# A gather ring of eight slots in place of nine in a layer with expert retrieval

## The edit

The ring has eight slots in place of nine. A gather therefore waits for the slot eight before it to be free, and there is one semaphore of arrival less. The ring tile shrinks by one slot of 8 KB in each partition. What is gathered, computed and stored, and the order of the instructions on every engine, stay as they are.

```diff
@@ -49,7 +49,7 @@
 SLOT0 = [sum(N_SLOTS[:n]) for n in range(len(PEERS) + 1)]
 BATCH = 2
 BATCH0 = [s // BATCH for s in SLOT0]
-RING = 9
+RING = 8
 DIAGS = 4
 SMALL = 4
 ROWS = 5
```

## The program it belongs to

```python
def block(xb):
    q = (xb @ w_query).reshape(PEER_BLOCK, PEER_HEADS, 2, PEER_HALF)
    sc = jnp.einsum('thcd,hcnd->thcn', q, sub_keys).astype(jnp.float32)
    top_s, top_i = lax.top_k(sc, PEER_TOPK)
    ...
    idx = jnp.take_along_axis(cand_idx.reshape(PEER_BLOCK, PEER_HEADS, -1), best_j, axis=-1)
    gate = jax.nn.softmax(best_s, axis=-1)
    u = jnp.take(expert_u, idx, axis=0)
    h = jax.nn.gelu(jnp.einsum('td,thkd->thk', xb, u).astype(jnp.float32), approximate=False)
    wgt = (gate * h).astype(xb.dtype)
    return jnp.einsum('thk,thkd->td', wgt, jnp.take(expert_v, idx, axis=0))
```

## The kernel as it stood

| | us |
|---|---|
| median of 3 runs | 3305.03 (3301.8 to 3305.89) |
| profiled execution | 3303.38 |
| its span in the trace | 3300.7 |

### One profiled run, no edit

One profiled execution on the slowest core, in us unless ns is written; L12 is line 12 of the kernel. 1 busy time (PEld: TensorE's weight loads), 2 busy tenths in 40 slices (PEclk: granted clock), 3 DMA queues, 4 the chain that ended last, 5 costly groups with the idle time before them and its releaser, 6 DMA issues.

```text
span 3300.7 us, 28769 instructions
## 1 busy us (share of the span) xinstructions
PE 2633.7 (80%) x7884; PEld 1459.0 (44%) x7884; DVE 2414.2 (73%) x5518; ACT 664.5 (20%) x1986; POOL 1228.4 (37%) x1060
## 2 busy tenths in 40 slices
PE   8894988888879888887878788888888866667766
PEld 6662644444545344454445444444445422222222
DVE  1214688997677999877678988867578999867666
ACT  1201221232111222221121222221121211111111
POOL 0001343343434334443443444433343444444543
PEclk9996999999999999999999999999989988898888
DMA  5343999999999999999999999999999999999997
GB/s 171 114 94 124 397 404 415 400 420 391 420 418 420 406 405 420 420 418 420 420 395 420 417 395 419 414 420 420 420 393 419 407 373 421 421 421 412 421 422 321
DMA packets 208839, 1258.33 MB, mean 381 GB/s; under 512 B 32173, under 2 KB 39933, under 8 KB 73505
## 3 DMA queue, kind: packets, MB, share of 16 engines
q0 software_dynamic: 152064, 1107.36, 81.5%
q1 hardware_dynamic: 55416, 144.81, 12.0%
q10 hardware_dynamic: 1200, 4.33, 0.3%
HBM read 1250.73 MB, written 5.79 MB: 381 GB/s over the span
## 4 chain that ended last, share of the span: by engine, by line
DMA 33%; PE 29%; DVE 27%; issue 4%; DVEq 3%; ACT 3%; POOL 1%; SPq 0%; POOLq 0%; ACTq 0%
DMA ring<-in_uv,idx 33%; PE acc L713 15%; DVE ring L960 10%; PE pj L696 8%; DVEq L946 3%; DVE acc_v L970 3%; PE wide L889 1%; PE pj L872 1%; ACT diag L515 1%; DVE hw L965 1%; PE wide L872 1%; DVE big L1286 1%; DVE ipart L1293 1%; POOL ring L489 1%; DVE topi L1247 1%
## 5 line engine op out<-in xcount | busy, mean ns | idle before, releaser
L713 PE MATMUL acc<-ring,diag 128*128 128x512 f32 (+1 forms) x3168 | 1638.7, 661 | 595.9 <-ACT diag L515 591.8
L489 POOL DMA_INDIRECT ring<-in_uv,idx x1056 | 1228.2, 1163 | 2043.4 <-PE acc L713 1546.1
L960 DVE CUSTOM_DVE_ANT_0 ring<-ring,xb 128x1024 f32<-128x1024 f32 x1056 | 1274.2, 1224 | 441.4 <-DMA ring<-in_uv,idx 436.4
L713 PEld LDWEIGHTS acc<-ring,diag 128*128 128x128 f32 (+1 forms) x3168 | 626.9, 207 | 1440.1 <-issue 1431.7
L696 PE MATMUL pj<-xm,wring 128*128 128x256 f32 (+2 forms) x2624 | 632.3, 392 | 8.0 <-DMA wring<-in_w_a 7.4
L696 PEld LDWEIGHTS pj<-xm,wring 128*128 128x128 f32 x2624 | 501.5, 193 | 171.7 <-issue 96.7
L505 ACT ACTIVATE hgelu<-hdot 128x2 f32<-128x2 f32 x528 | 107.2, 203 | 1586.7 <-DVE hdot L960 1586.6
L515 ACT ACTIVATE diag<-ident,hw 128x128 f32<-128x128 f32 x768 | 279.4, 396 | 491.8 <-DVE hw L965 489.4
L970 DVE SCALAR_TENSOR_TENSOR acc_v<-ring,hw,acc_v 128x1024 f32<-128x1024 f32 x264 | 339.3, 1285 | 26.0 <-issue 1.3
L965 DVE TENSOR_TENSOR hw<-hgelu,gate 128x2 f32<-128x2 f32 x528 | 84.9, 161 | 92.1 <-ACT hgelu L505 70.6
L889 PE MATMUL wide<-wring,xm 128*128 128x256 f32 x512 | 119.7, 383 | 1.6 <-DVE xm L1158 1.6
(11 more groups left out here) (195 smaller groups left out, 1373.4 us busy)
## 6 DMA issues: line engine op xcount, KB each, us to landing
wring<-in_w_a SPq DMA_DIRECT2D x168, 512.0 KB, 7.9
wring<-in_w_q SPq DMA_DIRECT2D x64, 576.0 KB, 8.0
ring<-in_uv,idx POOLq DMA_INDIRECT x1056, 14.5
xm<-in_xT SPq DMA_DIRECT2D x4, 1024.0 KB, 21.7
xb<-in_x_rows SPq DMA_DIRECT2D x8, 512.0 KB, 11.5
out_y_prompt<-xb ACTq DMA_DIRECT2D x8, 512.0 KB, 8.2
att<-in_ln_g SPq DMA_DIRECT2D x4, 512.0 KB, 7.7
att<-in_ln_b SPq DMA_DIRECT2D x4, 512.0 KB, 9.8
```

The costliest lines, as they stand in the source:

```text
L489: pool.indirect_dma_start(ring[:, s % RING, :], None, uv, bass.IndirectOffsetOnAxis(ap=idx[:, n % ROWS, j:j + 1], axis=0))\
L713: k = mm(acc[0:width, c * 512:(c + 1) * 512], diag[:, r % DIAGS, 0:width], ring[:, s % RING, D + c * 512:D + (c + 1) * 512], start=(s == f ...
L960: V.tensor_tensor_reduce(u, u, x, 1.0, 0.0, ALU.mult, ALU.add, hdot[:, k, j:j + 1])\
```

## Measured

Run time stayed within half a per cent, up by 0.49%.

| | before | after |
|---|---|---|
| median, us | 3305.03 (3301.06 to 3307.08) | 3321.39 (3317.97 to 3322.15) |
| profiled execution, us | 3303.38 | 3322.15 |
| its span, us | 3300.7 | 3320.1 |

The ring of eight is slower by 16.4 us, a ratio of 1.0049 with a 95% interval of 1.0035 to 1.0064. The two profiled executions stand 18.8 us apart.

A forecast was written before the change was run, and what follows sets the result against it. Gathers were taken to bound the kernel from about 315 us on; stalls in some eleven slices, 2.5 us each, gave 28 to 55 us, taken as 32: 3305 + 32 = 3337 us, range 3311 to 3372.

The forecast's parts named there:

- the gathers bound the kernel and no work is removed: From about 315 us to the end, gathers bound at 420 to 422 GB/s; the change only takes one gather out of the queue.
- in undisturbed stretches only the landing gets shorter: Full stretches: cycle 22.4 us in place of 25.2, about 11.7 us left for the transfer, above 5.4; no time change.
- the loss comes when consumers hold slots for long: Where the queue already runs dry, slots come free late; each stall dries the queue one gather, 2.5 us, sooner.
- the consumer is the layer norm: VectorE's layer norm holds up the dots, so gathers land but slots come free late; throughput falls to 385 or 371 GB/s.
- one 39 us stretch of the chain: At VectorE's layer norm the chain stays on the engines from 1677.08 to 1716.16 us, where the next gather enters.
- eleven low slices: Some eleven of 35 gathering slices of 82.5 us hold the shortfall from 420 GB/s: 282 summed, 55 us at most.
- The sum of 32 us: One or two stalls per low slice at 2.5 us make 28 to 55 us, less what later surplus hides; taken as 32.
- eight slots might cover every stall: Strongest opposing case: dips are weight traffic, not dry queues, and time stays at 3305 us; chance of same 0.11.

The follow-up runs named there:

- the lighter top-k: Kernel before, with the mask-product look-up of chosen pairs replaced by one copy: 3285.70 us with nine slots, 3297.01 with eight.

## Looking back

### Why the prediction was right in direction and range, and wrong about the place

**The main cause.** The ring of eight costs 16.4 us. With one gather less queued, the DMA queue runs low sooner whenever consumers hold slots back, above all while VectorE also does top-k and the dots are late. At most three gathers were outstanding for 743 us in place of 336. The gathers' bandwidth bounds the stretches between, which run at 420 GB/s with nine slots and with eight, so what is lost is not made up there. With nine places in memory but GpSimd held to eight gathers ahead, the kernel took 3325.0 us against 3306.6; with that limit only in the top-k stretches 3317.3; with it only outside them 3305.8. So the top-k stretches carry about 10.8 of 18.5 us (5 to 13 by the interval).

**That the gathers bound the kernel and no work is removed: right.** The full stretches run at 420 to 422 GB/s with nine slots and with eight. The Trainium skill, page "DMA: Bandwidth & Descriptors", section "Where 436 GB/s comes from", puts the ceiling of the 16 ports at 435 GB/s; the trace comes within 3 to 4% of it. The same section has the HBM side bind transfers between HBM and SBUF, at about 358 GB/s; these gathers read HBM and ran above that, so here the measurement decides.

**That in undisturbed stretches only the landing gets shorter: right, and close in number.** The forecast was that 11.7 us would remain for a transfer in place of 14.5. The median from issue to landing became 11.9. From 1430 to 1670 us both kernels move 420 GB/s. The least, 5.4 us, is the same in both: what lies between it and the median is read here as queueing, the stock that bridges a hold-up.

**That the loss comes when consumers hold slots for long: right. That the consumer is the layer norm: not borne out.** The prediction read one 39 us stretch of the chain at a layer norm and let it stand for all dips. Of its eleven low slices only two hold that layer norm, which begins at 1677 and 2414 us; where it begins at 951 us, the slice has 418 GB/s. The window of 371 GB/s that it quoted, 2610 to 2670 us, lies in a top-k stretch; there VectorE spends 22 us on top-k and 5 on the layer norm that ends a block. Limited to eight ahead only in the stretches without top-k, three layer norms of either kind among them, the kernel lost nothing (ratio 1.0002, 0.9993 to 1.0011). At the layer norm it had quoted, the chain without a transfer grew from 39.1 to 40.3 us only. The hold-ups that count are less conspicuous: in the top-k stretches VectorE is 87 to 89% busy and a gather lies 1.7 to 3.9 us on average before its dot begins, against 0.2 to 0.9 us in the stretches between them. With 132 us of mask products left out of the top-k, and so other rows gathered, the kernel with nine slots fell to 3285.7 us, and the step to eight cost 11.3 us in place of 16.4.

**The sum of 32 us: twice what was measured.** It took eleven of the profile's slices of 82.5 us as dips, one or two stalls in each, and a whole gather of 2.5 us per stall. The measured 16.4 us are 1.5 us for each of the eleven. A whole gather per stall is the price where the queue runs empty, and at nine slots it hardly ever did: one gather alone was outstanding for 10.4 us of 2971, never none, and with eight slots for 21.7 us. The DMA engines lacked a packet for an estimated 31.9 us before and 36.9 after. Mostly the queue runs low without running out, and that shows as packets recorded longer: the gathers' packets take 12.8 us more per engine. The range went from 6 to 67 us above the kernel before; that 16.4 lies in it is in part luck, since the place and the price of a stall were both off.

**That eight slots might cover every stall: no, and seven far less.** A ring of seven took 3392.5 us. The reserve above the least landing time, 14.5 - 5.4 = 9.1 us by the medians, shrinks to 6.5 with eight slots and 4.4 with seven. The first 2.6 us cost 16 us of run time, the next 2.1 about 70. That would follow if short hold-ups are more frequent than long ones; they were not counted by length.

**What stays open.** The first 48 slots lose 3 us by the landing times, and there the sum is what comes late (9.3 us after its dot begins, against 4 to 6 later). With the lighter top-k most of the gap that remains between nine and eight lies in the first 160 slots. Which work is behind that, of TensorE, ScalarE or what is left of the top-k, wasn't tried. Five of the layer norms that end a block run inside the top-k stretches and were not tried apart from them. The parts measured alone add up to some 13 of 18.5 us.

### What to carry to other kernels

Judge a prefetch depth by the slack between the median and the least time from issue to landing, stretch by stretch, and set it against how long consumers hold a slot there: here the ninth slot is worth 16 us, the eighth about 70. Before you blame a hold-up that stands out in the chain, limit the depth in that stretch alone and look at the time; here the missing gather cost 10.8 us where the consuming engine is steadily near 90% busy, and nothing in the stretches with the one long layer norm. And where gathers bound the kernel, work taken off such a consumer is worth time too: 132 us less on VectorE gave 20.8 us, some 4.5 of them ahead of the first gather.

### What was unexpected in the hardware

A DMA queue that runs low hardly looks idle. From 980 to 1430 us the DMA share goes only from 1.01 to 1.00 while throughput falls from 414 to 407 GB/s. Packets are recorded as longer: with eight slots their median stays at 312 ns, but the mean is 314 ns with five gathers outstanding and 347 with two. Read GB/s, not the share.
